# First phase of a diffusion backbone on one core: x transposed before it is modulated, shift and scale kept as columns, decay strips spread out by DMA

## The chip, the core and the metric

The kernel runs on one core of a Trainium2 chip. The metric is the device time of one launch in microseconds. The core has TensorE (PE; its weight loads are listed apart as PEld), VectorE (DVE), ScalarE (ACT), GpSimd (POOL) and SyncE (SP). SP, ACT and POOL each issue DMAs on a queue of their own; all queues share 16 DMA engines.

## What is computed

Two layers of a backbone over 512 latent tokens and 256 context tokens of width 1024: retention with four heads, then Fourier mixing, each followed by a mixture of experts. The change touches what stands ahead of the retention's projections: the modulated norm of all 768 tokens, and the decay weights of the heads.

```python
mx = jnp.split(silu(c) @ w_mod[i] + b_mod[i], 6)       # latent tokens: shift, scale, gate, ...
mc = jnp.split(silu(c_ctx) @ w_mod[i] + b_mod[i], 6)   # context tokens
hx = rmsnorm(x, norm_mix[i]) * (1 + mx[1]) + mx[0]
hc = rmsnorm(ctx, norm_mix[i]) * (1 + mc[1]) + mc[0]
# retention: log_g = log_sigmoid(decay_logit); the weight of key j for query i is
# exp(|i - j| * log_g), forward and backward each with a decay of its own per head
```

## The kernel before, in words

Everything is fp32; a product is made of three matmuls of a high and a low half (helper `three`). A phase is one block with a stream of instructions for each engine, written by hand and tied by semaphores; phases are separated by a barrier of all engines.

`phase_first` has to leave `hTh` and `hTl`, high and low half of the modulated tokens, transposed: eight blocks of 128 channels by 768 tokens. Its parts, by engine:

- SP loads `c`, the identity, then the part of `w_mod` for shift and scale in eight chunks of 1 MB (L134, two chunks for each slice of 512 columns, four buffers `wm`), then the first head's weights (L139).
- PE turns `c` into columns (L147), multiplies the eight chunks (L156, 64 matmuls on two rows: latent and context), spreads the finished rows over all partitions (L166), and at the end transposes the modulated tokens (L176).
- ACT issues the loads of the distance table, bias, six token blocks and the norm row, makes `silu(c)` (L192) and the decay exponentials (L206 to L209, for each head), sums squares (L217), copies the spread rows to `md` (L221) and rounds the transposed tokens to `hTh` (L227).
- DVE makes the log decays (L253 to L266), the strips of each head (L277 to L282, 128 rows of 1536), adds the bias to a row (L271), multiplies scale and norm (L297), modulates six blocks of tokens (L304, L307) and makes the low half (L317).
- POOL stores the four strips (L238) and raises the mean square to the power of minus one half (L240).

`phase_heads` follows. Its loop over four heads begins on PE with the projections of the first head (L324 to L326); before a chunk's matmuls ACT makes its high half (L558) and DVE its low half (L673). Between weight chunks DVE also weighs rows of `w_mod` for later (L702), of which PE makes sums (L476) and POOL stores the result (L634). DVE rotates queries and keys (L730 to L733), and PE's fifth chunk waits for it. SP loads the head's strip (L448) far ahead of its use (L747).

Of the kernel before, what the change touches and what calls it, by code (L numbers as in the profile page):

```python
# [21 lines left out]
ALU = mybir.AluOpType  # L22
# [3 lines left out]
P = 128  # L26
# [14 lines left out]
STRIPS = XR + CR  # L41
H = 512
# [49 lines left out]
def phase_first(nc, a, scr, ident, minus_half, cT, hTh, hTl, raw):  # L92

    SL = 2 * D // H
    NCH = 2 * SL
    EW = 2 * XR + 2 * CR
    with ExitStack() as ctx:  # L100
        sb, sem, banks = alloc(nc, ctx, "first")
        crow, csilu = sb("crow", [2 * KT, P]), sb("csilu", [2 * KT, P])
        wm = sb("wm", [P, 4, 4, H])
        brow = sb("brow", [2, 2 * D])
        dist, dl = sb("dist", [P, EW]), sb("dl", [P, 2 * HEADS])
        t = sb("t", [P, 8, 2 * HEADS])
        ex, strip = sb("ex", [P, EW]), sb("strip", [P, HEADS, STRIPS])
        xt = sb("xt", [P, NTOK, D])
        md, nm, junk = sb("md", [P, 4, D]), sb("nm", [P, D]), sb("junk", [P, D])
        ss, rs = sb("ss", [P, NTOK]), sb("rs", [P, NTOK])  # L110
        pm, pc, pT = banks("pm", 2), banks("pc", 1)[0], banks("pT", 4)
        s_c, s_id, s_b, s_dist, s_dl = (sem(n) for n in ("c_in", "id_in", "b_in", "dist_in", "dl_in"))
        w_in = [sem(f"w_in{i}") for i in range(NCH)]
        s_silu, s_cT, s_cTs, half_ok = sem("c_silu"), sem("c_transposed"), sem("cT_ready"), sem("minus_half")
        chunk_used, row_ready, md_row = sem("chunk_used"), sem("row_ready"), sem("mod_row_on_all_partitions")
        dv, lg, e_ready, strip_ready = sem("dve_steps"), sem("log_decay"), sem("exps_ready"), sem("strip_ready")
        s_exp, strip_out = sem("exp_abs"), sem("strip_out")
        x_in = [sem(f"x_in{i}") for i in range(NTOK)]
        md_in, nm_in, sq, ms, rs_ready = sem("mod_rows_spread"), sem("norm_row_in"), sem("squares"), sem("mean_square"), sem("rs_ready")
        w1_in = sem("head_weights_in")  # L120
        h_ready, tr, hi, lo = sem("h_ready"), sem("transposed"), sem("hi_ready"), sem("lo_ready")
        w_view = a["w_mod"][0].rearrange("(b k p) n -> b p k n", p=P, k=4)
        with nc.Block() as block:

            @block.sync
            def _(sp):
# [3 lines left out]
                for c in range(NCH):  # L130
                    if c >= 4:

                        sp.wait_ge(chunk_used, c - 3)
                    sp.dma_start(wm[:, c % 4], w_view[c % 2, :, :, (c // 2) * H:(c // 2 + 1) * H]).then_inc(w_in[c], 16)  # L134

# [7 lines left out]
            @block.tensor  # L143
            def _(pe):
                pe.wait_ge(s_id, 16)
                pe.wait_ge(s_silu, 1)
                pe.transpose(pc[:, 0:2 * KT], csilu[:], ident[0:2 * KT, 0:2 * KT]).then_inc(s_cT, 1)  # L147
                pe.wait_ge(s_cTs, 1)
                for c in range(NCH):
                    sl = c // 2  # L150
                    if c % 2 == 0 and sl >= 2:
                        pe.wait_ge(row_ready, sl - 1)
                    pe.wait_ge(w_in[c], 16)
                    for k in range(4):
                        kk = (c % 2) * 4 + k
                        mm = pe.matmul(pm[sl % 2][0:2, :], cT[:, kk:kk + KT + 1:KT], wm[:, c % 4, k, :],  # L156
                                       start=kk == 0, stop=kk == KT - 1)
                    mm.then_inc(chunk_used, 1)

                for sl in range(SL):  # L160
                    pe.wait_ge(row_ready, sl + 1)
                    for s in range(2):
                        n = 2 * sl + s
                        if n >= 4:
                            pe.wait_ge(md_in, n - 3)
                        pe.matmul(pT[n % 4][:, :], ident[0:2, s:s + 1].to_broadcast([2, P]), brow[:, sl * H:(sl + 1) * H],  # L166
                                  start=True, stop=True).then_inc(md_row, 1)
                pe.wait_ge(md_in, 2 * SL)
                for tb in range(NTOK):
                    pe.wait_ge(h_ready, tb + 1)  # L170
                    for half in range(2):
                        n = 2 * tb + half
                        if n >= 4:
                            pe.wait_ge(lo, n - 3)
                        for k in range(4):
                            ins = pe.transpose(pT[n % 4][:, k * P:(k + 1) * P],  # L176
                                               xt[:, tb, (4 * half + k) * P:(4 * half + k + 1) * P], ident[:])
                        ins.then_inc(tr, 1)

            @block.scalar  # L180
            def _(act):
                act.dma_start(dist[:], a["distances"]).then_inc(s_dist, 16)
                act.dma_start(brow[0:1, :], a["b_mod"][0:1, 0:2 * D]).then_inc(s_b, 16)
                act.dma_start(brow[1:2, :], a["b_mod"][0:1, 0:2 * D]).then_inc(s_b, 16)
                for tb in range(NTOK):
# [3 lines left out]
                act.dma_start(nm[:], a["norm_mix"][0:1, :].to_broadcast([P, D])).then_inc(nm_in, 16)  # L189
                act.preload_act_table(ACT.Silu)  # L190
                act.wait_ge(s_c, 32)
                act.activation(csilu[:], crow[:], ACT.Silu).then_inc(s_silu, 1)  # L192
                act.wait_ge(s_cT, 1)
                act.activation(cT[:], pc[:, 0:2 * KT], ACT.Copy).then_inc(s_cTs, 1)

# [3 lines left out]
                act.wait_ge(lg, 1)  # L199
                act.wait_ge(s_dist, 16)  # L200

                def exps(h):
                    if h:
                        act.wait_ge(strip_ready, h)
                    fwd, bwd = t[:, 7, h:h + 1], t[:, 7, HEADS + h:HEADS + h + 1]
                    act.activation(ex[:, 0:XR], dist[:, 0:XR], ACT.Exp, scale=fwd)  # L206
                    act.activation(ex[:, XR:2 * XR], dist[:, XR:2 * XR], ACT.Exp, scale=bwd)
                    act.activation(ex[:, 2 * XR:2 * XR + CR], dist[:, 2 * XR:2 * XR + CR], ACT.Exp, scale=fwd)
                    act.activation(ex[:, 2 * XR + CR:], dist[:, 2 * XR + CR:], ACT.Exp, scale=bwd).then_inc(e_ready, 1)  # L209

                for h in range(HEADS):
                    exps(h)
                for tb in range(NTOK):
# [4 lines left out]
                for n in range(2 * SL):  # L218
                    sl, s = n // 2, n % 2
                    act.wait_ge(md_row, n + 1)  # L220
                    act.activation(md[:, 2 * s + sl * H // D, sl * H % D:sl * H % D + H], pT[n % 4][:, :], ACT.Copy  # L221
                                   ).then_inc(md_in, 1)
                for tb in range(NTOK):
                    for half in range(2):
                        n = 2 * tb + half
                        act.wait_ge(tr, n + 1)
                        act.activation(hTh[:, 4 * half:4 * half + 4, tb * P:(tb + 1) * P],  # L227
                                       pT[n % 4][:, :].rearrange("p (k c) -> p k c", k=4), ACT.Copy).then_inc(hi, 1)

            @block.gpsimd  # L230
            def _(pool):
                pool.dma_start(dl[:], a["ret_decay"].rearrange("o a h -> o (a h)").to_broadcast([P, 2 * HEADS])
# [1573 lines left out]
```

## Time and profile before

| | us |
|---|---|
| median of 3 runs | 2065.03 (2063.86 to 2066.41) |
| the profiled execution | 2065.7 |
| its span, first to last instruction | 2063.9 |
| end of the first phase's last DVE instruction | 86.03 |
| PE busy in the span | 1899.6 (92%) |

The first phase takes the first 86 us; from about 91 us on PE has little idle time until the end. The page prints the share of busy time in 40 slices, so the first phase is less than two of them; it has to be read in stretches of its own. Times in the views below are microseconds from the span's start.

### The profile page before, as it was taken

How to read it: one execution, taken by the hardware profiler on the slowest of the kernel's cores; microseconds unless marked ns; L12 is line 12 of the kernel's file. 1: busy time of each engine (PE TensorE's matmuls, PEld its weight loads, DVE VectorE, ACT ScalarE, POOL GpSimd, SP SyncE). 2: the span in 40 equal slices, each digit the busy share in tenths (PEclk: the TensorE clock that was granted, in tenths of full speed). 3: DMA queues.
4: the chain of work that ended last, by engine and by line, in shares of the span. 5: the costliest groups of instructions: out<-in, count | busy, mean ns of one | idle time of the engine just before them, and what ended most of it. 6: DMA issues, size and time to landing. Idle time of an engine off the chain costs nothing. (4 is left out here: it accounts for less than half of the span.)

```text
span 2063.9 us, 26355 instructions
## 1 busy us (share of the span) xinstructions
PE 1899.6 (92%) x8522; PEld 1531.0 (74%) x8522; DVE 1557.1 (75%) x1515; ACT 1068.6 (52%) x988; POOL 184.1 (9%) x225
## 2 busy tenths in 40 slices
PE   6699999999969799999999999688899999999993
PEld 1477777786758668888888888577588888888882
DVE  4674856757442679999999999545798989898985
ACT  4313131221331357777777777432577777676762
POOL 0012322141210010000000000200100000000002
PEclk9599999999979799999999999798899999999997
DMA  9275556657363299999999998420999999999994
GB/s 365 90 237 156 195 193 202 204 163 251 104 255 96 89 398 400 387 398 393 395 390 392 394 395 331 173 84 37 405 394 385 396 389 394 396 394 397 388 385 152
DMA packets 137838, 600.71 MB, mean 291 GB/s; under 512 B 15375, under 2 KB 27575, under 8 KB 87500
## 3 DMA queue, kind: packets, MB, share of 16 engines
q1 hardware_dynamic: 113658, 516.88, 64.4%
q0 software_dynamic: 10896, 38.32, 5.7%
q10 hardware_dynamic: 13252, 45.11, 5.5%
q8 instruction: 17, 0.28, 0.1%
q14 instruction: 15, 0.12, 0.0%
HBM read 547.27 MB, written 52.99 MB: 291 GB/s over the span
## 5 line engine op out<-in xcount | busy, mean ns | idle before, releaser
L1297 DVE TENSOR_TENSOR moe_wl<-raw,moe_wh 128x2048 fp32r<-128x2048 f32 x388 | 874.4, 2288 | 79.6 <-ACT moe_wh L1211 74.4
L1211 ACT ACTIVATE moe_wh<-raw 128x2048 fp32r<-128x2048 f32 x388 | 718.9, 1909 | 145.6 <-PE moe_pg L326 103.2
L324 PE MATMUL moe_pg<-moe_wh,moe_xh 128*128 128x512 f32 x528 | 209.2, 396 | 3.3 <-DVE moe_xl L1303 1.6
L324 PE MATMUL heads_pj<-heads_wh,hTh 128*128 128x512 f32 (+1 forms) x512 | 197.5, 386 | 14.1 <-DVE heads_rt L733 8.0
L326 PE MATMUL moe_pg<-moe_wh,moe_xl 128*128 128x512 f32 x528 | 206.4, 391 | 0.0
L325 PE MATMUL moe_pg<-moe_wl,moe_xh 128*128 128x512 f32 x528 | 205.4, 389 | 0.0
L324 PE MATMUL moe_pu<-moe_wh,moe_xh 128*128 128x512 f32 x512 | 203.2, 397 | 0.0
L324 PE MATMUL moe_pd<-moe_wh,moe_hh 128*128 128x512 f32 x512 | 202.6, 396 | 0.0
L326 PE MATMUL moe_pu<-moe_wh,moe_xl 128*128 128x512 f32 x512 | 200.7, 392 | 0.0
L326 PE MATMUL moe_pd<-moe_wh,moe_hl 128*128 128x512 f32 x512 | 200.1, 391 | 0.0
L325 PE MATMUL moe_pu<-moe_wl,moe_xh 128*128 128x512 f32 x512 | 199.9, 390 | 0.0
L325 PE MATMUL moe_pd<-moe_wl,moe_hh 128*128 128x512 f32 x512 | 199.1, 389 | 0.0
L326 PE MATMUL heads_pj<-heads_wh,hTl 128*128 128x512 f32 (+1 forms) x512 | 193.5, 378 | 0.0
L325 PE MATMUL heads_pj<-heads_wl,hTh 128*128 128x512 f32 (+1 forms) x512 | 193.5, 378 | 0.0
L558 ACT ACTIVATE heads_wh<-head_raw 128x1024 fp32r<-128x1024 f32 x52 | 55.0, 1064 | 218.7 <-DMA head_raw<-in_ret_w_in_dram 218.6
L324 PEld LDWEIGHTS heads_pj<-heads_wh,hTh 128*128 128x128 f32 x512 | 96.9, 189 | 50.8 <-issue 15.7
L702 DVE SCALAR_TENSOR_TENSOR heads_macc<-head_raw,cT,heads_macc 128x512 f32<-128x512 f32 x140 | 112.2, 802 | 21.4 <-DMA head_raw<-in_w_mod_dram 17.2
L324 PEld LDWEIGHTS moe_pg<-moe_wh,moe_xh 128*128 128x128 f32 x528 | 99.5, 188 | 23.7 <-DVE moe_wl L1297 2.5
L326 PEld LDWEIGHTS moe_pg<-moe_wh,moe_xl 128*128 128x128 f32 x528 | 99.1, 188 | 21.4
L325 PEld LDWEIGHTS moe_pg<-moe_wl,moe_xh 128*128 128x128 f32 x528 | 99.3, 188 | 19.8
L326 PEld LDWEIGHTS moe_pu<-moe_wh,moe_xl 128*128 128x128 f32 x512 | 96.5, 188 | 20.9
L326 PEld LDWEIGHTS moe_pd<-moe_wh,moe_hl 128*128 128x128 f32 x512 | 96.1, 188 | 20.7
(298 smaller groups left out, 2816.2 us busy)
## 6 DMA issues: line engine op xcount, KB each, us to landing
raw<-in_moe_w_gate_dram SPq DMA_DIRECT2D x132, 1024.0 KB, 7.6
raw<-in_moe_w_up_dram SPq DMA_DIRECT2D x128, 1024.0 KB, 7.7
raw<-in_moe_w_down_dram SPq DMA_DIRECT2D x128, 1024.0 KB, 8.9
head_raw<-in_w_mod_dram SPq DMA_DIRECT2D x80, 512.0 KB, 4.5
ys_scr<-tok ACTq DMA_DIRECT2D x34, 512.0 KB, 8.4
head_raw<-in_ret_w_in_dram SPq DMA_DIRECT2D x32, 512.0 KB, 5.1
tok<-xs_scr ACTq DMA_DIRECT2D x32, 512.0 KB, 8.7
xs_scr<-heads_zero POOLq DMA_DIRECT2D x25, 512.0 KB, 7.2
```

Source lines behind the costliest of these rows:

```text
L324: pe.matmul(out, lhs[0], rhs[0], start=start, stop=False)
L325: pe.matmul(out, lhs[0], rhs[1], start=False, stop=False)
L326: return pe.matmul(out, lhs[1], rhs[0], start=False, stop=stop)
L558: act.activation(wh[:, cc], raw[:, slot], ACT.Copy).then_inc(hi, 1)
L702: ins = dve.scalar_tensor_tensor(macc[:, v % 2], raw[:, slot, k % 2], cT[:, k:k + 1], mbias[:] if k == 0 else macc[:, v % 2], ALU.mult, AL ...
L1211: act.activation(wh[:, c % RING:c % RING + 2], raw[:, c % RAW:c % RAW + 2], ACT.Copy).then_inc(hi, 1)
L1297: dve.tensor_tensor(wl[:, c % RING:c % RING + 2], raw[:, c % RAW:c % RAW + 2], f(wh[:, c % RING:c % RING + 2]), ALU.subtract).then_inc(lo, 1)
```

## The change

- **Loads.** ACT no longer loads the distance table of 128 rows and the spread norm row. POOL loads two rows of decay logits and, in eight pieces, one row of distances for four partitions (a head on each). The token loads are issued after `silu(c)`. The chunks of `w_mod` come in the order of slices 0, 2, 1, 3, so that shift and scale of the first 512 channels are there after four.
- **Tokens.** Each block is scaled by its own norm factor as soon as its squares are summed (`normed`), transposed by PE between the chunks' matmuls (`TOK_AFTER`), and copied to `xT`, half by ACT and half by DVE.
- **Shift and scale.** A finished row is transposed by PE, four times 2x128 (`ROW_AFTER`), to columns. For each of eight channel blocks ACT writes `hTh` with scale and shift per partition, DVE makes the same in fp32 (`hf`) and subtracts.
- **Decays.** DVE makes one row for each head, 4 x 1790, and POOL stores it. In the heads phase POOL writes each row 128 times to a buffer of row length 1791; read with row length 1790 it gives each partition a row shifted by one. SP reads the strip of a head in two DMAs.

```diff
+    SLICES = (0, 2, 1, 3)
+    ROW_AFTER, TOK_AFTER = {2: 0, 4: 1, 6: 2, 7: 3}, {2: (0,), 3: (1, 2), 4: (3, 4), 5: (5,)}
...
-                for sl in range(SL):
-                    pe.wait_ge(row_ready, sl + 1)
...
+                    if c in ROW_AFTER:
+                        transpose_row(ROW_AFTER[c])
+                    for tb in TOK_AFTER.get(c, ()):
+                        transpose_x(tb)
...
-                act.dma_start(dist[:], a["distances"]).then_inc(s_dist, 16)
...
+                    act.activation(hTh[:, k, 0:SEQ], xT[:, k, 0:SEQ], ACT.Identity, scale=scale[:, k, 0:1], bias=shift[:, k, 0:1])
+                    act.activation(hTh[:, k, SEQ:], xT[:, k, SEQ:], ACT.Identity, scale=scale[:, k, 1:2], bias=shift[:, k, 1:2]
+                                   ).then_inc(hi, 1)
...
+                def low_part(k):
+                    if k >= 2:
+                        dve.wait_ge(lo, k - 1)
+                    own.inc(dve.tensor_scalar(hf[:, k % 2, 0:SEQ], xT[:, k, 0:SEQ], scale[:, k, 0:1], shift[:, k, 0:1],
+                                              ALU.mult, ALU.add))
+                    own.inc(dve.tensor_scalar(hf[:, k % 2, SEQ:], xT[:, k, SEQ:], scale[:, k, 1:2], shift[:, k, 1:2],
+                                              ALU.mult, ALU.add))
+                    own.after(dve)
+                    dve.wait_ge(hi, k + 1)
+                    dve.tensor_tensor(hTl[:, k], hf[:, k % 2], f(hTh[:, k]), ALU.subtract).then_inc(lo, 1)
...
+                            sp.wait_ge(strips_made, 16 * HEADS)
+                            shifted = scr["strips"][bass.ds(h, 1), P - 1:P - 1 + P * VEC].rearrange("o (p q) -> (o p) q", q=VEC)
+                            sp.dma_start(strip[:, 0:XR], shifted[:, 0:XR]).then_inc(strip_in, 16)
+                            sp.dma_start(strip[:, XR:], shifted[:, XV:XV + CR]).then_inc(strip_in, 16)
...
+                for h in range(HEADS):
+                    pool.dma_start(scr["strips"][h:h + 1].rearrange("o (p q) -> (o p) q", q=VEC + 1)[:, 0:VEC],
+                                   scr["decays"][h:h + 1].to_broadcast([P, VEC])).then_inc(strips_made, 16)
```

PE's stream at the start of the first phase before. `first_pm` are the banks that the chunks' products are summed in; a row with x8 is two chunks (the trace has two matmuls for each of these):

```order
L147 MATMUL first_pc0<-ident,first_csilu 128x16
L156 MATMUL first_pm0<-first_wm,cT 2x512 x8
L156 MATMUL first_pm1<-first_wm,cT 2x512 x8
L156 MATMUL first_pm0<-first_wm,cT 2x512 x8
L156 MATMUL first_pm1<-first_wm,cT 2x512 x8
L166 MATMUL first_pT0<-first_brow,ident 128x512
L166 MATMUL first_pT1<-first_brow,ident 128x512
L166 MATMUL first_pT2<-first_brow,ident 128x512
L166 MATMUL first_pT3<-first_brow,ident 128x512
```

and now, from the first two chunks on. `first_pr` holds a row of shift or scale transposed, `first_pT` tokens transposed:

```order
L186 MATMUL first_pm0<-first_wm,cT 2x512 x8
L186 MATMUL first_pm1<-first_wm,cT 2x512 x4
L165 MATMUL first_pr0<-ident,first_brow 128x2 x4
L175 MATMUL first_pT0<-ident,first_xt 128x128 x4
L175 MATMUL first_pT1<-ident,first_xt 128x128 x4
```

The transposes of rows and tokens have moved from behind all eight chunks to between them, here behind the third.

DVE at the end of the first phase, before, from the last row of scale on (`first_md` is shift and scale on all partitions, `first_xt` the tokens):

```order
L271 TENSOR_TENSOR first_brow<-first_pm1,first_brow 2x512
L293 TENSOR_SCALAR first_ss<-first_ss 128x6
L297 SCALAR_TENSOR_TENSOR first_md<-first_md,first_nm 128x1024 x2
L304 SCALAR_TENSOR_TENSOR first_xt<-first_xt,first_rs,first_md 128x1024
L307 TENSOR_TENSOR first_xt<-first_xt,first_md 128x1024
```

and now, from the fourth block of low halves on (`first_hf` is a block in fp32, `first_brow` the rows, `first_shift` and `first_scale` the columns):

```order
L326 TENSOR_SCALAR first_hf<-first_xT,first_scale,first_shift 128x512
L328 TENSOR_SCALAR first_hf<-first_xT,first_scale,first_shift 128x256
L332 TENSOR_TENSOR hTl<-first_hf,hTh 128x768
L288 TENSOR_TENSOR first_brow<-first_pm0,first_brow 2x512
L295 COPY first_shift<-first_pr0 128x8
L288 TENSOR_TENSOR first_brow<-first_pm1,first_brow 2x512
L298 SCALAR_TENSOR_TENSOR first_scale<-first_pr1,first_ncol 128x8
```

The third and fourth row now stand behind four blocks of low halves on DVE, and four more blocks stand behind them.

POOL at the start of the heads phase before (`xs_scr` is a buffer in memory that is filled with zeros):

```order
L620 MEMSET heads_ones 128x1
L621 MEMSET heads_zero 128x128
L622 MEMSET heads_mbias 128x512
L628 DMA xs_scr<-heads_zero 1024x1x128
L629 UNCONDITIONAL_BRANCH
```

and now (`strips_scr` are the strips in memory, `decays_scr` the rows that they are made from):

```order
L673 MEMSET heads_ones 128x1
L674 MEMSET heads_zero 128x128
L675 MEMSET heads_mbias 128x512
L682 DMA strips_scr<-decays_scr 128x1790 x4
L684 DMA xs_scr<-heads_zero 1024x1x128
L685 UNCONDITIONAL_BRANCH
```

Four DMAs, each of 128 rows of 1790, stand ahead of what POOL issued first, on the same queue.

## Rows read from the trace of the kernel before

**Rows 1.** Windows: busy us of PE, PEld, DVE, ACT, POOL (instructions); granted clock; DMA; GB/s

```profile
0.00:17.70 17.70, 0.28 (x1) 0.18 (x1) 4.34 (x26) 3.52 (x6) 1.06 (x6) 1.00 0.90 310
17.70:48.00 30.30, 30.21 (x64) 5.55 (x64) 17.43 (x18) 17.21 (x23) 1.63 (x3) 1.00 1.04 396
48.00:60.50 12.50, 11.99 (x17) 4.35 (x16) 1.51 (x4) 7.30 (x14) 1.89 (x2) 0.59 0.32 119
60.50:86.10 25.60, 11.78 (x48) 9.41 (x48) 24.34 (x26) 7.30 (x13) 0.00 (x0) 0.50 0.00 1
...
90.80:94.60 3.80, 3.80 (x9) 3.03 (x10) 3.23 (x3) 1.40 (x2) 0.00 (x0) 0.50 0.85 250
...
104.00:121.00 17.00, 17.00 (x89) 13.87 (x88) 12.88 (x23) 3.09 (x4) 1.34 (x3) 1.00 0.76 246
```

**Rows 2.** Timeline of PE, DVE, ACT: start, us, instructions, [idle time before and its end]

```profile
17.74 30.40 PE L156 MATMUL first_pm<-first_wm,cT 128*2 128x512 f32 x64 [7.00 <-DMA first_wm<-in_w_mod_dram]
48.08 11.91 PE L166 MATMUL first_pT<-first_brow,ident 2*128 2x512 f32 x16
65.74 1.94 PE L176 MATMUL first_pT<-ident,first_xt 128*128 128x128 f32 x8 [5.75 <-DVE first_xt L307]
...
90.76 0.79 PE L324 MATMUL heads_pj<-heads_wh,hTh 128*128 128x512 f32 x1 [6.08 <-DVE heads_wl L673]
...
85.34 0.69 DVE L317 TENSOR_TENSOR hTl<-first_pT,hTh 128x512 fp32r<-128x512 f32 x1 [0.16 <-ACT hTh L227]
...
8.47 0.31 ACT L192 ACTIVATE first_csilu<-first_crow 16x128 f32<-16x128 f32 x1 [1.27 <-DMA first_crow<-in_c_ctx_dram]
```

**Rows 3.** Windows of line 156: PE busy and matmuls before and after the clock rose

```profile
17.70:22.90 5.20, 5.16 (x7) 0.83 (x8) 1.00 1.03 410
22.90:48.00 25.10, 25.05 (x59) 4.72 (x57) 1.00 1.05 393
```

**Rows 4.** Lines 176, 468 (transposes) and 799: ns min/median/max, first and last start

```profile
L176 PE MATMUL first_pT<-ident,first_xt x48: 417/421/477, 65.7 to 84.3; 128*128 128x128 f32 x48
...
L468 PE MATMUL heads_pS<-ident,heads_qk x64: 270/272/273, 164.3 to 528.8; 128*128 128x128 f32 x64
...
L799 DVE TENSOR_SCALAR heads_og<-heads_og,heads_mv x16: 545/548/1358, 211.3 to 570.5; 128x512 f32<-128x512 f32 x16
```

**Rows 5.** DMA view: first chunk (KB, us to landing), two queues from 10 to 17

```profile
first_wm<-in_w_mod_dram SPq DMA_DIRECT2D x1, 1024.0 KB, 15.5
...
q10 hardware_dynamic: 518, 1.88, 65.8%
q1 hardware_dynamic: 519, 1.03, 37.9%
```

**Rows 6.** Groups by line and form, DVE and ACT: busy us, mean ns, idle before

```profile
L281 DVE TENSOR_TENSOR first_strip<-first_ex 128x896 f32<-128x896 f32 x4 | 4.4, 1092 | 0.1
...
L282 DVE TENSOR_TENSOR first_strip<-first_ex 128x640 f32<-128x640 f32 x4 | 3.3, 825 | 0.1
...
L271 DVE TENSOR_TENSOR first_brow<-first_pm,first_brow 2x512 f32<-2x512 f32 x4 | 2.6, 672 | 0.0
...
L1618 ACT ACTIVATE mix_th<-mix_traw,mix_rs 128x512 fp32r<-128x512 f32 x4 | 2.9, 724 | 5.6 <-POOL mix_rs L1542 3.4 <-PE mix_pU L326 2.3
```

**Rows 7.** Timeline of the first head, DVE, PE and POOL, 104 to 125

```profile
104.06 0.06 DVE L714 MEMSET heads_pad<- 1x1 f32 x1
...
124.21 0.42 DVE L733 TENSOR_TENSOR heads_rt<-heads_pj,heads_rope 128x256 f32<-128x256 f32 x1
...
113.45 1.02 PE L476 MATMUL heads_pS<-heads_macc,heads_ones 128*1 128x512 f32 x2
...
117.10 0.54 POOL L634 DMA_DIRECT2D mod_scr<-heads_mout  x1 [28.17 <-DVE heads_mout L720]
```

**Rows 8.** DMA view: a strip stored (48.4 to 53.2), then POOL's queue (188 to 197)

```profile
strips_scr<-first_strip POOLq DMA_DIRECT2D x1, 768.0 KB, 4.6
...
q0 software_dynamic: 632, 2.29, 97.0%
```

More of the change, by code:

```diff
@@ L104, in phase_first @@
         brow = sb("brow", [2, 2 * D])
[L105 to L109, printed above, removed]
+        shift, scale, ncol = sb("shift", [P, KT, 2]), sb("scale", [P, KT, 2]), sb("ncol", [P, KT, 1])
+        dist, ex = sb("dist", [HEADS, 2 * VEC]), sb("ex", [HEADS, 2 * VEC])
@@ L198, in _, with squares @@
                 act.activation(t[:, 1, :], t[:, 0, :], ACT.Exp, scale=-1.0).then_inc(s_exp, 1)
[L199 to L213, printed above, removed]
+                def squares(tb):
                     act.wait_ge(x_in[tb], 16)
@@ L217, in _ @@
                     act.activation(junk[:], xt[:, tb, :], ACT.Square, accum_out=ss[:, tb:tb + 1]).then_inc(sq, 1)
[L218 to L222, printed above, removed]
-                for tb in range(NTOK):
[L224 to L228, printed above, removed]
+                squares(0)
@@ new lines, in _ @@
+                squares(1)
+                act.wait_ge(lg, 1)
+                act.wait_ge(s_dist, 16 * 8)
+                for s in range(4):
+                    part = slice(OFF[s], OFF[s] + (XV if s < 2 else CV))
+                    last = act.activation(ex[:, part], dist[:, part], ACT.Exp, scale=t[:, 7, s % 2:s % 2 + 1])
+                last.then_inc(e_ready, 1)
+                for tb in range(2, NTOK):
+                    squares(tb)
+                for tb in range(NTOK):
+                    act.wait_ge(tr, 2 * tb + 1)
+                    act.activation(xT[:, 0:4, tb * P:(tb + 1) * P], pT[2 * (tb % 2)][:, :].rearrange("p (k c) -> p k c", k=4),
+                                   ACT.Copy).then_inc(copied_a, 1)
@@ new lines, in _ @@
+                dve.wait_ge(s_b, 32)
+                mean(0)
+                row(0)
+                mean(1)
+                normed(0)
+                mean(2)
+                normed(1)
+                mean(3)
+                normed(2)
+                copy_T(0)
+                decays()
+                mean(4)
+                normed(3)
+                copy_T(1)
+                row(1)
+                mean(5)
+                normed(4)
+                copy_T(2)
+                normed(5)
@@ new lines, in _ @@
+                dve.wait_ge(s_ncol, 1)
+                column(0)
+                for tb in range(3, NTOK):
+                    copy_T(tb)
+                column(1)
+                dve.wait_ge(columns, 2)
+                dve.wait_ge(copied_a, NTOK)
+                dve.wait_ge(copied_d, NTOK)
+                for k in range(4):
+                    low_part(k)
+                row(2)
+                column(2)
+                row(3)
+                column(3)
+                dve.wait_ge(columns, 4)
@@ L322, in three @@
+                for k in range(4, KT):
+                    low_part(k)
 def three(pe, out, lhs, rhs, start, stop):
```

206 lines of the change are left out of this document (110 added, 96 removed).

## The prediction, made before the changed kernel was run

> **What bounds the kernel now.** I read the stretches of the first phase first, since the page's slices are too wide for it, then PE's timeline, then the DMAs that PE waits for. Until 17.7 us PE does nothing but one transpose, and the DMA engines are busy for 90% of that time [rows 1]: PE waits for the first chunk of `w_mod` [rows 2]. From 17.74 it runs 64 matmuls without a gap, 30.40 us, and ends at 48.1 [rows 2]. Then a tail follows in which hardly anything overlaps: 12 us in which PE spreads rows and ACT copies them, and 25.6 us in which DVE is busy for 24.34 with modulating and splitting and the others follow it, while the DMA engines stand still (1 GB/s) [rows 1]. DVE's last instruction ends at 86.03 [rows 2]. The first matmul of the heads starts at 90.76 [rows 2]; from 104 on PE is busy all the time [rows 1]. So all of the first 86 us is on the path, in three parts: the wait for the first chunk (17.7), the chunks (30.4), the tail (37.9). What is saved there is saved in the whole, unless the heads lose it.
>
> The clock matters in two places. The matmuls start at half speed: the first seven take 5.16 us, the others 0.425 us each (25.05 us for the 59 that the second window counts) [rows 3]; a chunk is 8 of them, 3.4 us at 2.4 GHz, and 5.6 us for the very first. In the tail the granted clock is 0.50, which is 1.2 GHz, and still 0.50 in the first 3.8 us of the heads [rows 1].
>
> **The start.** The changed kernel takes 1.5 MB of distances and the spread norm row off ACT's queue, and issues the token loads only after `silu(c)`. Today the first chunk is issued at 2.1 and takes 15.5 us to land, because the two queues share the engines packet by packet: from 10 to 17, ACT's queue (q10) moved 1.88 MB and SP's (q1) 1.03 MB, with as many packets [rows 5]; that is 0.27 and 0.15 MB per us, 0.42 together. A 0.79 MB store without much beside it landed in 4.6 us [rows 8], of which the bytes need 1.9; the rest, 2.7, I take as fixed, 1.0 ahead of the bytes and 1.7 behind. Alone the first chunk would land at 2.1 + 2.7 + 2.5 = 7.3; with tokens beside it all the time at 2.1 + 2.7 + 7.1 = 11.9. Today `c` is there at 8.47, behind the distances [rows 2]; without them I put `silu` at about 3.9 and the first token bytes at 4.6 (an estimate). By then 1.5 us x 0.42 = 0.63 MB are in, the other 0.42 MB take 2.8 us, and the chunk lands at 9.1. ACT issues six token loads ahead of the copy of `cT`, and is through by about 7.5, so the chunk is what PE waits for. **PE starts at 9.1, not 17.7.** The second chunk lands when 2.1 MB have passed at 0.15 beside the tokens, at about 16.3; after that the DMA engines have only chunks to move and stay ahead of PE. The distances now come by ten small loads of POOL, which has nothing else to do; they are needed after the log decays, at about 15, and a delay of some us there would only use up slack on DVE.
>
> **The chunks.** PE works in this order: the first chunk until 14.7, a wait until 16.3, then five more chunks with the transposes of six token blocks and of two rows between them. A transpose takes 272 ns at 2.4 GHz against 421 at 1.2 [rows 4], and eight in a row start 0.11 apart: 1.0 us a block. So 16.3 + 5 x 3.4 + 6 x 1.0 + 2 x 0.5 for the rows = 40.3. DVE has to scale the blocks in time: two `mean`, `normed` of 1024 columns (0.8 to 1.1 us from the 0.55 of 512 [rows 4]), copies like the 0.67 of line 271 [rows 6], and once the decays on four partitions, four operations of about 1.2 us (1.09 for 896 columns, now 1023 [rows 6]). By my count its second row add ends about 1 us before PE asks for it; I add 1 us for this and the hand-overs: **the sixth block is transposed at 41.3.**
>
> **The end.** The order on DVE decides it. It copies the last block (0.7) and makes a column (0.2): 42.2. Then come four low halves. One is a `tensor_scalar` of 512 columns (0.55 [rows 4]), one of 256 (0.27 to 0.55; I take 0.41) and a subtraction of 768, between 0.83 for 640 and 1.09 for 896 [rows 6], 0.96; with the usual overlap of neighbours 1.8 us (1.6 to 2.1). ACT's part, 0.72 for 512 columns [rows 6] and less for 256, about 1.1 a block, runs beside it and ahead of it: nothing, and if it were late, DVE would wait for `hi`, at most 0.7 us in the first block. So four blocks: 49.4. Only then does DVE add the third row (0.7, 50.1). PE has finished the seventh chunk at 45 and waits for this row, because its transposes stand ahead of the eighth chunk. They take 0.5; the eighth chunk runs from 50.6. PE was idle for five us by then: 3.4 us at 2.4 GHz, up to 6.8 at 1.2; I take 5.6 as for the first chunk, which also started from idle: 56.2. Fourth row 0.8, transposes 0.5, column 0.3, and four more low halves, 7.2: **the phase ends at 65.0**, 21.0 us before 86.03. The saving is 8.6 at the start, and 12.4 in what follows.
>
> Here a rule of the Trainium skill can be put beside a row. The row: a `tensor_scalar` of 512 fp32 columns takes 548 ns [rows 4], where one result per cycle would be near 0.68, as a copy or add of 512 (0.67 [rows 6]). VectorE: DVE Perf Modes, section "Mode 2×_2P — use both read ports for one tensor", says that such an operation with source and destination in SBUF makes two results a cycle. By the page's 0.96 GHz and its start-up of some 150 cycles I estimate 0.42 for 512 columns and 0.29 for 256. The phase would then end about 1.9 us sooner, at 63. The trace agrees only half with it, so the sum above goes by the row.
>
> **The heads.** POOL now issues four DMAs from memory to memory, 0.92 MB each, at the very start of the heads (3.7 MB). Nothing in the trace copies memory to memory. Nearest rows: a strip stored, 0.79 MB in 4.6 us, some 0.4 MB per us; and POOL's queue alone for 9 us, 2.29 MB at 97% of the engines, 0.26 MB per us [rows 8]. So they keep the engines busy for 9 to 14 us, exactly when SP loads rows of `w_mod` for DVE. Packets are shared one by one, and theirs may be long, so SP's loads can get a quarter or so of the engines until then. PE does not need these loads directly at first: its first sum starts at 113.45, while the row is ready at 104.06 [rows 7], 9.4 us of cover. But DVE works in order, and its rotations, which PE's fifth chunk needs, end only at 124.63 [rows 7], with PE never idle there; the cover at that place is about one us. I count a delay of 3 to 4 us on DVE at the start, of which half is made up by then: 2.5 us lost on PE (0 if the loads catch up, 12 if the copies go half as fast). The strip of a head is loaded in two DMAs instead of one, long before its use: nothing. The barrier and the slow first 3.8 us of the heads stay as they are: nothing, or 1.8 gained if the clock did not fall.
>
> **The sum.** 21.0 - 2.5 = 18.5 us. From the profiled execution, 2065.7 (span 2063.9), this makes 2047.2; it lies 0.7 above the median of 2065.03, so against the median I say 2047.
>
> **Rivals.**
> - *Shorter still.* The eighth chunk runs at 2.4 GHz, the low halves at the lower bound, and the heads lose nothing: 2.2 + 1.6 + 2.5 more, 2041. For it: each is a bound that a row allows. Against: all have to come together.
> - *The heads take more back.* The copies run half as fast, or their long packets shut SP out for longer; DVE is 5 to 12 us late at the rotations: 2050 to 2057. For it: one us of cover [rows 7]. Against: 9.4 us of cover at the first sum, and the loads run at 85% of the engines for only part of that time [rows 1].
> - *The clock stays low.* The chunks are now cut up by waits and transposes. If PE ran at 1.2 GHz throughout, the five chunks would cost 17 us more, the transposes 0.15 x 48 = 7, the eighth chunk 1.2, less 2 us of waiting that this would fill: the phase ends at 88, and with the heads' 2.5 the result is 2065 + 2 + 2.5, about 2069, or 2066 if the heads lose nothing: no change that can be told. For it: while PE spread the rows, matmul after matmul, the granted clock fell (0.59 from 48 to 60.5 [rows 1]). TensorE: Matmul & The Clock Gate, section "HAM oscillation — how this bites in real kernels", describes kernels whose PE starts cold after each wait for data; by it this case would come about. Against: the chunks themselves held the clock for 25 us [rows 3], and the waits between them are short.
> - *Slower: POOL stands behind its own copies.* POOL stores a row of `w_mod` at 117.10 [rows 7], waits for it to land and only then makes rotated keys; that store is queued behind the four copies and the zeros, 4.2 MB. At 0.15 MB per us or more they are through in time. Below that every us is a us of PE: at 0.06 MB per us they last 70 us, until 159, and POOL is some 40 late: 2065.7 - 21 + 40 = 2085. For it: all 128 rows of a copy read the same 7 KB, which no row here does from memory to memory. The point from which it costs more than it brings is about 0.085 MB per us. Against: POOL's queue has moved three times that [rows 8].
>
> **How the numbers follow.** 2047, from 2043 to 2051, has a chance of 0.54; shorter still (2038 to 2043) 0.18; more taken back (2051 to 2059) 0.18; clock low 0.04; slower 0.06. The range from 2038 to 2059 leaves out the last two, and a little at each end. What a measurement of this kernel can tell from no change is about 0.2%, 4 us. Faster by more than that: 0.54 + 0.18 + 0.18 = 0.90; within it 0.04; slower 0.06.
>
> **What would show it.** The first matmul of line 186 near 9; DVE's second `normed` and the six blocks done near 41; PE idle for about five us ahead of the third row's transposes, with the granted clock after it; the first phase's last DVE instruction near 65 and the first matmul of the heads 4.7 later; POOL's four copies landing within 15 us, and PE's idle time in the first head under 4 us. It is wrong if PE waits between the chunks for `normed` or for rows, if the low halves take over 2.1 us each, or if PE waits for the rotations by more than 12.

## The result and the profile after

| | us |
|---|---|
| the changed kernel, median of 20 runs | 2058.95 (2054.98 to 2063.83) |
| the kernel before, 20 runs beside it | 2063.63 (2059.74 to 2068.84) |
| ratio of the two, 95% interval | 0.9982 (0.9974 to 0.9990) |
| forecast | 2047 (2038 to 2059), 18 us below the time before |

The change brings 0.18%, some 4 us (4.7 between the medians), which is at the edge of what can be told from no change and a quarter of the 18 us forecast; the median lies at the very end of the forecast range. The profiled execution of the changed kernel took 2063.8 (span 2062.2), 4.9 more than its median, so the two traces are compared stretch by stretch and not by their ends.

The windows of the changed kernel by stage (columns as in [rows 1]) answer to [rows 1]:

```profile
0.00:7.40 7.40, 0.38 (x2) 0.29 (x3) 0.32 (x2) 2.85 (x5) 5.67 (x15) 1.00 0.60 197
7.40:16.50 9.10, 5.43 (x8) 0.79 (x8) 3.66 (x25) 4.30 (x8) 0.57 (x1) 1.00 1.04 396
16.50:42.20 25.70, 23.18 (x88) 7.95 (x88) 13.58 (x23) 9.68 (x16) 5.84 (x6) 1.00 0.97 341
42.20:52.10 9.90, 4.63 (x17) 1.45 (x16) 8.00 (x15) 5.49 (x9) 0.00 (x0) 1.00 0.01 3
52.10:59.00 6.90, 6.44 (x12) 1.36 (x12) 0.57 (x2) 0.00 (x0) 0.00 (x0) 0.51 0.00 0
59.00:68.70 9.70, 0.98 (x6) 0.33 (x4) 7.89 (x14) 4.90 (x8) 0.00 (x0) 0.67 0.00 0
...
73.40:79.40 6.00, 5.98 (x14) 4.78 (x15) 3.29 (x3) 1.47 (x2) 0.31 (x1) 0.50 0.99 317
...
104.00:110.10 6.10, 1.27 (x11) 1.07 (x9) 4.11 (x7) 3.60 (x5) 0.51 (x1) 1.00 0.83 285
110.10:117.00 6.90, 5.77 (x14) 4.55 (x15) 5.75 (x16) 0.00 (x0) 4.89 (x8) 0.51 0.39 133
```

The first phase, the first six rows, has the stages that were forecast: the first chunk, the wait for the second, chunks with transposes between them, four low halves while PE waits, the eighth chunk at half speed (granted clock 0.51), four more low halves. From 42 to 69 the DMA engines stand still. The heads then start at half speed for 6.0 us, where [rows 1] shows 3.8 before. The last two rows are new: before, PE was busy for all 17 us from 104 on [rows 1]; now it is busy for 1.27 of 6.10 us, and the next 6.90 run at half speed.

PE's timeline, and DVE's at the end of the first phase (columns as in [rows 2]):

```profile
7.42 5.43 PE L186 MATMUL first_pm<-first_wm,cT 128*2 128x512 f32 x8 [3.15 <-DMA first_wm<-in_w_mod_dram]
16.54 3.60 PE L186 MATMUL first_pm<-first_wm,cT 128*2 128x512 f32 x8 [3.68 <-DMA first_wm<-in_w_mod_dram]
22.62 3.60 PE L186 MATMUL first_pm<-first_wm,cT 128*2 128x512 f32 x8 [2.49 <-DMA first_wm<-in_w_mod_dram]
...
42.21 1.09 PE L175 MATMUL first_pT<-ident,first_xt 128*128 128x128 f32 x8
43.24 3.60 PE L186 MATMUL first_pm<-first_wm,cT 128*2 128x512 f32 x8
52.56 0.58 PE L165 MATMUL first_pr<-ident,first_brow 2*128 2x2 f32 x4 [5.72 <-DVE first_brow L288]
53.07 6.49 PE L186 MATMUL first_pm<-first_wm,cT 128*2 128x512 f32 x8
...
73.42 0.79 PE L374 MATMUL heads_pj<-heads_wh,hTh 128*128 128x512 f32 x1 [12.67 <-DVE heads_wl L729]
...
51.83 0.67 DVE L288 TENSOR_TENSOR first_brow<-first_pm,first_brow 2x512 f32<-2x512 f32 x1
...
67.71 0.96 DVE L332 TENSOR_TENSOR hTl<-first_hf,hTh 128x768 fp32r<-128x768 f32 x1
```

PE starts at 7.42 (17.74 before [rows 2]), has the sixth block done at 43.3, and waits 5.72 us for the third row, which DVE adds only after its four low halves. DVE ends at 68.67 (86.03 before), the heads' first matmul starts at 73.42 (90.76 before): 17.3 us sooner.

The first head, DVE and then PE; it answers to [rows 7]:

```profile
86.88 0.75 DVE L758 SCALAR_TENSOR_TENSOR heads_macc<-head_raw,cT,heads_mbias 128x512 f32<-128x512 f32 x1 [10.19 <-DMA head_raw<-in_w_mod_dram]
...
95.48 0.06 DVE L770 MEMSET heads_pad<- 1x1 f32 x1
...
109.68 0.41 DVE L786 TENSOR_TENSOR heads_rt<-heads_pj,heads_rope 128x256 f32<-128x256 f32 x1
...
111.23 0.77 PE L374 MATMUL heads_pj<-heads_wh,hTh 128*128 128x512 f32 x1 [5.95 <-DVE heads_rt L789]
```

DVE stands for 10.19 us before its first product with a row of `w_mod`. That product starts 13.5 us after the heads' first matmul, against 3.9 before; the first row is summed 22.1 us after it (13.3 before), and the rotations begin 36.3 after it (26.7). PE then waits 5.95 us for them. The two lines of before that these are compared with:

```profile
94.66 0.75 DVE L702 SCALAR_TENSOR_TENSOR heads_macc<-head_raw,cT,heads_mbias 128x512 f32<-128x512 f32 x1 [0.64 <-DMA head_raw<-in_w_mod_dram]
...
117.42 0.41 DVE L730 TENSOR_TENSOR heads_rt<-heads_pj,heads_rope 128x256 f32<-128x256 f32 x1
```

The landing of SP's loads is what DVE's first wait ends with. The DMA view from 70.5 to 76 (KB each, median us from issue to landing) shows what DVE waited for:

```profile
strips_scr<-decays_scr POOLq DMA_DIRECT2D x4, 895.0 KB, 12.7
head_raw<-in_w_mod_dram SPq DMA_DIRECT2D x3, 512.0 KB, 16.0
```

and the same view from 78 to 86 what the two queues moved (packets, MB, share of the engines):

```profile
q0 software_dynamic: 299, 1.86, 69.7%
q1 hardware_dynamic: 294, 0.57, 28.2%
```

SP's loads take 16.0 us; before, those issued from 88 to 104 took 6.3:

```profile
head_raw<-in_w_mod_dram SPq DMA_DIRECT2D x6, 512.0 KB, 6.3
```

POOL's queue (q0) and SP's (q1) pass the same number of packets, 299 and 294, but POOL's are 6.2 KB on average and SP's 1.9, so SP gets 0.07 MB per us. The Trainium skill says how that comes about in DMA: Bandwidth & Descriptors, section "Queues, rings and completion order": each engine takes turns between the queues that have work, packet by packet. The trace agrees, by these two counts.

To compare runs I use two points of PE's timeline: the heads' first matmul, and the first transposed queries and keys, behind the rotations (90.76 [rows 2] and 164.3 [rows 4] before). Between them lie 73.5 us before, and 83.4 in the changed kernel:

```profile
156.85 1.03 PE L521 MATMUL heads_pS<-ident,heads_qk 128*128 128x128 f32 x8
```

So 9.9 of the 17.3 us are lost in this one stretch. Theory A: the copies hold up SP's loads, DVE is late, and PE waits and then runs at half speed. Against it stand three rivals: the loss belongs to the new first phase or to the shorter way into the heads; it lies in the later heads (the strip in two DMAs); or it is the length of the packets, not the number of bytes.

### The profile page after: what moved, and what is told of

Read it like the earlier page. It is cut to its first block and busy times, and to the rows that moved or that the text cites. A ratio compares the mean times of both kernels' runs of the same rounds, so it can differ in the third digit from the quotient of the medians.

```text
span 2062.2 us, 26396 instructions
## 1 busy us (share of the span) xinstructions
PE 1894.2 (92%) x8523; PEld 1529.3 (74%) x8523; DVE 1543.3 (75%) x1522; ACT 1060.6 (51%) x979; POOL 193.9 (9%) x240
## 5 line engine op out<-in xcount | busy, mean ns | idle before, releaser
L374 PE MATMUL heads_pj<-heads_wh,hTh 128*128 128x512 f32 (+1 forms) x512 | 199.8, 390 | 28.1 <-DVE heads_rt L789 14.5
L376 PEld LDWEIGHTS moe_pg<-moe_wh,moe_xl 128*128 128x128 f32 x528 | 99.1, 188 | 21.4
L376 PEld LDWEIGHTS heads_pj<-heads_wh,hTl 128*128 128x128 f32 x512 | 98.1, 192 | 18.9
```

The costliest lines, as they stand in the source:

```text
L374: pe.matmul(out, lhs[0], rhs[0], start=start, stop=False)
L376: return pe.matmul(out, lhs[1], rhs[0], start=False, stop=stop)
```

## The experiments

Runs 1 to 4 and 6 to 8 start from the changed kernel, run 5 from the kernel before. Times are medians beside runs of the kernel before on the same chip (2064.40 for runs 1, 2, 6 and 7, 2063.66 for 3, 4, 5 and 8). The changed kernel itself was not among them: a difference from it is one from its median of 2058.95, which was taken beside 2063.63.

**1. The copies in the first phase.**

```diff
                 pool.dma_start(scr["decays"], vec[:]).then_inc(vec_out, 16)
                 pool.wait_ge(vec_out, 16)
+                for h in range(HEADS):
+                    pool.dma_start(scr["strips"][h:h + 1].rearrange("o (p q) -> (o p) q", q=VEC + 1)[:, 0:VEC],
+                                   scr["decays"][h:h + 1].to_broadcast([P, VEC])).then_inc(scr["made"], 16)
```

The same loop is taken out of the heads; SP waits for the copies where it did.

> POOL issues the four copies in the first phase, right behind the store of the decays (about 43 us), where the DMA engines stand still until 70. Theory A (the copies at the start of the heads shut SP's loads of w_mod out): these loads land 4 to 6 us after their issue again, DVE's first product is about 5 us after the first matmul of the heads (13.5 in the changed kernel, 3.9 before), the rotations begin about 27 us after it (36.3 and 26.7), PE's wait of 5.95 us ahead of its fifth chunk and the half speed behind it are gone, and 9 to 10 us come back: 2049 (2047 to 2051). Rival (the loads are late for another reason, such as the shorter first phase, or the loss lies in the later heads): 2057 to 2060.

Measured: 2050.91 (2050.11 to 2052.08), ratio 0.9935 (0.9919 to 0.9950). PE's two points, and DVE's first product:

```profile
73.14 0.79 PE L379 MATMUL heads_pj<-heads_wh,hTh 128*128 128x512 f32 x1 [12.68 <-DVE heads_wl L732]
...
147.58 1.03 PE L527 MATMUL heads_pS<-ident,heads_qk 128*128 128x128 f32 x8
...
77.22 0.75 DVE L761 SCALAR_TENSOR_TENSOR heads_macc<-head_raw,cT,heads_mbias 128x512 f32<-128x512 f32 x1 [0.81 <-DMA head_raw<-in_w_mod_dram]
```

74.4 us between the points instead of 83.4, DVE's first product 4.1 us after the first matmul, no wait of PE ahead of the rotations and no fall of the clock behind it: theory A holds, and 8.0 us come back by the medians (9.7 by the ratios to the kernel before, 0.9982 and 0.9935). From 78.9 to 130 PE is busy throughout, at a granted clock of 1.00:

```profile
78.90:130.00 51.10, 51.10 (x239) 40.47 (x238) 38.17 (x59) 7.02 (x8) 8.52 (x13) 1.00 0.73 239
```

The copies themselves were through at 58, ten us before the phase ends. Alone, they moved 3.67 MB in 14.6 us:

```profile
q0 software_dynamic: 576, 3.67, 87.2%
```

**2. The same bytes in short packets.**

```diff
-                    pool.dma_start(scr["strips"][h:h + 1].rearrange("o (p q) -> (o p) q", q=VEC + 1)[:, 0:VEC],
-                                   scr["decays"][h:h + 1].to_broadcast([P, VEC])).then_inc(strips_made, 16)
+                    to = scr["strips"][h:h + 1].rearrange("o (p q) -> (o p) q", q=VEC + 1)
+                    for q in range(0, VEC, VEC // 5):
+                        pool.dma_start(to[:, q:q + VEC // 5], scr["decays"][h:h + 1, q:q + VEC // 5].to_broadcast([P, VEC // 5])
+                                       ).then_inc(strips_made, 16)
```

> The copies stay at the start of the heads and move the same bytes, but each in five DMAs of 358 columns: packets of 1432 bytes instead of 7160. If the queues share an engine packet by packet, so that the length of the others' packets sets SP's share (2048 of 9208 bytes now, 2048 of 3480 then), the first loads of w_mod land 7 us sooner and most of the loss is gone: 2052 (2050 to 2054). If it is the number of bytes that counts, it changes nothing: 2059.

Measured: 2059.99 (2058.48 to 2068.54), ratio 0.9982 (0.9968 to 0.9995): nothing gained. The queues from 78 to 90, and PE's two points:

```profile
q0 software_dynamic: 739, 2.12, 60.1%
q1 hardware_dynamic: 747, 1.45, 40.6%
```

```profile
73.19 0.79 PE L374 MATMUL heads_pj<-heads_wh,hTh 128*128 128x512 f32 x1 [12.68 <-DVE heads_wl L731]
...
159.39 1.03 PE L521 MATMUL heads_pS<-ident,heads_qk 128*128 128x128 f32 x8
```

The packets were shorter (2.9 KB on average in these 12 us, more than the 1.4 of a piece), the counts are about equal again, and SP got 0.12 MB per us instead of 0.07. But the copies stayed beside SP's loads for longer, and the stretch is 86.2 us, even 2.8 longer. The rule on turns holds; what I had taken from it, that SP's share decides the loss, does not. The run does not part length and bytes cleanly, since the pieces were also slower: both queues together moved 0.28 MB per us from 70.4 to 94.6, until the last pieces landed, against 0.32 in the changed kernel from 70.6 to 88.4. That DVE's chain needs the last of several loads, which comes when nearly all bytes of both queues are through, fits this run; runs 3 and 4 test it.

**3. One copy at the start, the others a head ahead of their use.** POOL copies head 0 at the start of the heads, and head h + 1 ahead of the zeros late in head h.

```diff
+                copy_strip(0)
...
+                    copy_strip(h + 1)
                     for b in range(XZ):
```

> POOL issues only the first head's copy at the start of the heads, and in each head the next one's, ahead of the zeros late in the head (one more than is needed at the end, and one more row of decays stored). Theory (what counts is how many bytes stand beside SP's first loads of w_mod): 0.92 MB hold them up by some 3 us instead of 12, of which about 1 is covered: 2 to 3 us lost instead of 10, 2052 (2050 to 2054). Rival (one copy in that place is enough to make DVE late by the full amount, or the copies in the later heads cost as much as they save): 2057 to 2060.

Measured: 2051.35 (2050.10 to 2053.12), ratio 0.9939 (0.9926 to 0.9952).

```profile
72.87 0.79 PE L375 MATMUL heads_pj<-heads_wh,hTh 128*128 128x512 f32 x1 [12.68 <-DVE heads_wl L734]
...
147.73 1.03 PE L522 MATMUL heads_pS<-ident,heads_qk 128*128 128x128 f32 x8
```

74.9 us: the first copy costs next to nothing in the stretch, and the copies late in a head nothing that shows in the time (0.4 us above run 1).

**4. Eight copies.** The second four go to rows that nothing reads.

```diff
-                for h in range(HEADS):
+                for h in range(2 * HEADS):
```

> Eight copies instead of four at the start of the heads, the second four into rows that nothing reads. Theory (PE's loss is the time that the copies share with SP's loads, less a small cover): 3.7 MB more, at the 0.21 to 0.28 MB per us that the copies have shown, cost 13 to 17 us more: 2074 (2071 to 2078). Rival (only the first three loads are held up, and DVE makes up the rest): 2061 to 2065. POOL's first store of a mod row stands behind all eight; if they are through by 109 us, this costs nothing more.

Measured: 2071.41 (2062.88 to 2076.75), ratio 1.0033 (1.0018 to 1.0048), 12.5 above the changed kernel.

```profile
13.88 6.38 PE L186 MATMUL first_pm<-first_wm,cT 128*2 128x512 f32 x8 [9.67 <-DMA first_wm<-in_w_mod_dram]
...
75.06 0.79 PE L374 MATMUL heads_pj<-heads_wh,hTh 128*128 128x512 f32 x1 [12.67 <-DVE heads_wl L729]
...
169.81 1.03 PE L521 MATMUL heads_pS<-ident,heads_qk 128*128 128x128 f32 x8
```

94.7 us. With no copy, one, four and eight at that place the stretch is 74.4, 74.9, 83.4 and 94.7 long. From the first copy on each costs 2.8 us, about what 0.92 MB take at the 0.32 MB per us that both queues moved together in the changed kernel (2.9); only the first is covered.

**5. The decays alone.** The first phase of the kernel before, with only the strips changed: decays on four partitions, copies at the start of the heads.

```diff
-                act.dma_start(dist[:], a["distances"]).then_inc(s_dist, 16)
...
-                strips(0)
-                strips(1)
...
+                decays()
```

> The first phase of the kernel before (rows spread by PE, tokens modulated ahead of their transposes, slices in order), with only the strips changed: decays on four partitions, the four copies at the start of the heads. Theory (the copies cost about 10 us wherever the first phase ends, and what the first phase wins by this part is the 1.5 MB of distances that no longer stand ahead of the first chunk): the heads start 7 to 8 us sooner than before, and lose 9 to 10 at the rotations: 2064 + 2 = 2066 (2063 to 2068). Rival (the loss in the heads comes from the new first phase and not from the copies): 2056 to 2058.

Measured: 2072.34 (2069.64 to 2075.27), ratio 1.0044 (1.0031 to 1.0058): slower than before by 8.7.

```profile
15.77 14.61 PE L158 MATMUL first_pm<-first_wm,cT 128*2 128x512 f32 x27 [7.50 <-DMA first_wm<-in_w_mod_dram]
...
88.61 0.79 PE L318 MATMUL heads_pj<-heads_wh,hTh 128*128 128x512 f32 x1 [6.09 <-DVE heads_wl L673]
...
172.02 1.03 PE L465 MATMUL heads_pS<-ident,heads_qk 128*128 128x128 f32 x8
```

83.4 us again, with the first phase of before: the loss does not come from the new first phase or from the shorter way into the heads. Run 1 keeps the strip in two DMAs and is rid of the loss, so it belongs to the copies. What I had wrong is the gain ahead of it. Without the distances the token loads go out at 1.7 on ACT's queue, and the first chunk lands at 15.6; the heads start 2.1 sooner than in the first trace of before, not 7 to 8 (and no sooner than the 88.8 of a later trace of before, run 9). In the changed kernel the tokens are issued after `silu(c)`, from 2.8 on, and the first chunk lands at 7.3.

**6. The third row first.** DVE adds the third row ahead of the first low half and the fourth behind the second.

```diff
-                for k in range(4):
-                    low_part(k)
                 row(2)
+                low_part(0)
+                low_part(1)
+                row(3)
+                low_part(2)
                 column(2)
-                row(3)
+                low_part(3)
                 column(3)
```

> DVE adds the third row ahead of the first low half, not behind the fourth, and the fourth row behind the second low half; all else stays. Theory (PE's wait of 5.72 us and the eighth chunk at half speed, 6.49 us, stand on the path only because the row add is queued behind four low halves): PE runs from the last block's transposes into the seventh and eighth chunk without a gap, DVE's 13 us of work follow each other, and the first phase ends near 60.5 instead of 68.67: 2051 (2049 to 2053). Rival (DVE alone sets the end of the phase, or the heads give back what they get sooner because the copies last as long): 2056 to 2059.

Measured: 2053.39 (2050.62 to 2058.27), ratio 0.9950 (0.9932 to 0.9968). The timeline of PE, then DVE's last low half:

```profile
43.04 3.60 PE L186 MATMUL first_pm<-first_wm,cT 128*2 128x512 f32 x8
46.57 0.40 PE L165 MATMUL first_pr<-ident,first_brow 2*128 2x2 f32 x4
46.90 3.60 PE L186 MATMUL first_pm<-first_wm,cT 128*2 128x512 f32 x8
...
67.38 0.79 PE L376 MATMUL heads_pj<-heads_wh,hTh 128*128 128x512 f32 x1 [15.71 <-DVE heads_wl L731]
...
61.67 0.96 DVE L332 TENSOR_TENSOR hTl<-first_hf,hTh 128x768 fp32r<-128x768 f32 x1
```

The wait and the half speed are gone: the eighth chunk takes 3.60 instead of 6.49. DVE ends at 62.63 instead of 68.67, not at 60.5, since it now waits 2.27 us for the fourth row, which I had placed one low half too early. The heads still lose 10 us (83.6 between the points), and 5.6 us remain of the 6.0 in the time.

**7. Both edits.**

> Both edits together: copies in the first phase and the third row added first. If the two losses are separate, they add up: 2059 - 10 - 8 = 2041 (2038 to 2044). If the copies, which then end about where the first phase ends, reach into the heads: up to 2 us more, 2043.

Measured: 2041.73 (2040.96 to 2043.25), ratio 0.9891 (0.9873 to 0.9909), 17.2 below the changed kernel: the two edits add up (8.0 and 5.6 alone). The 3.6 beyond their sum are not explained; in the traces the heads start 5.5 sooner and the stretch is 9.0 shorter (74.4 us), some 14.5 together.

**8. The tokens on SP's queue.** On top of 7, SP issues two token loads behind each of its second, third and fourth chunk, and the fourth row moves behind the third low half.

```diff
+                    for tb in ((), (0, 1), (2, 3), (4, 5))[c] if c < 4 else ():
+                        src = (a["x"][0, tb * P:(tb + 1) * P, :] if tb < NX
+                               else a["ctx"][0, (tb - NX) * P:(tb - NX + 1) * P, :])
+                        sp.dma_start(xt[:, tb, :], src).then_inc(x_in[tb], 16)
```

> Copies in the first phase and third row first, as in the run before, and two more edits: the token loads are issued by SP between its first four chunks (two behind the second, third and fourth each) instead of on ACT's queue beside them, and the fourth row is added behind the third low half. Theory (PE's waits for the second and third chunk, some 3.4 and 2.5 us, are there because the tokens' packets share the engines with the chunks): the second chunk lands before the first is multiplied, the sixth block is transposed near 37 to 38 instead of 43, the first phase ends near 55 instead of 62.6: 2035 (2033 to 2037). Rival (DVE's scaling of the blocks or the decays are late then, or the copies reach into the heads): 2039 to 2042.

Measured: 2037.99 (2035.43 to 2040.15), ratio 0.9872 (0.9856 to 0.9888), the fastest of all, 21 us below the changed kernel; its interval overlaps that of 7.

```profile
10.23 12.63 PE L192 MATMUL first_pm<-first_wm,cT 128*2 128x512 f32 x24 [5.88 <-DMA first_wm<-in_w_mod_dram]
...
38.92 1.09 PE L181 MATMUL first_pT<-ident,first_xt 128*128 128x128 f32 x8
```

Three chunks run without a gap and the sixth block is done at 40.0 instead of 43.3, although the first chunk came 2.8 us later in this execution. The phase ends at 57.8, not near 55. The difference is as large as the delay of the first chunk; that an earlier chunk would have brought all of it back is not shown, as the next two would have had to be there too.

**9. Both kernels again**, two executions each, for the later heads.

> The kernel before, unchanged, profiled again, to see which parts of the difference hold from one execution to the next. Theory (the start of the first phase and the first head are fixed, the rest is scatter): 90.8 us to the heads' first matmul and 73.5 from there to the first transposed queries, both within 0.5 us but for the landing of the first chunk; from there to the output projection 433.7, within 1.5. Rival (the later heads really take 3 us less than in the changed kernel): 433.7 here, 436.8 in every execution of the changed kernel.

> The changed kernel, unchanged, profiled again. Theory (copies beside SP's loads are the whole systematic loss; the 3 us lost in the later heads and the 2 us after them were this execution's clock): 83.4 us from the heads' first matmul to the first transposed queries again, then 433 to 435 instead of 436.8. Rival (the strip in two DMAs, or the later DMAs' places, cost each head about 1 us): 436.8 again.

> The kernel before, a third execution: as in the second, 73.5 and 433.7, within 0.5 and 1.5.

> The changed kernel, a third execution: 83.4, then 433 to 435 if the later loss was scatter, 436.8 if it belongs to the change.

The start of the heads' first matmul, the stretch, and from its end to the first matmul of the output projection, in us:

| | whole time | heads start | stretch | later heads |
|---|---|---|---|---|
| before, three executions | 2065.7, 2064.6, 2064.3 | 90.8, 88.8, 89.3 | 73.5, 73.6, 74.3 | 433.7, 435.6, 436.3 |
| changed, three executions | 2063.8, 2061.0, 2057.4 | 73.4, 73.5, 71.8 | 83.4, 83.4, 85.1 | 436.8, 434.4, 434.7 |

The old kernel scatters more than I had expected, by 2 us at the start and 2.6 in the later heads. The start gains 16.7 on average and the stretch loses 10.2. The later heads are equal (435.2 and 435.3): the 3 us that the first pair of traces showed there are scatter, and the strip in two DMAs costs nothing. At the output projection 6.4 are left; the medians say 4.7. The stages from there to the end scatter by some 4 us in these executions, so where that last 1.7 goes is not settled.

## Why the prediction was wrong

- **The failed step is "The heads": 2.5 us lost.** It is 10. The duration of the copies was near, if short: 9 to 14 us of busy engines and landing within 15 were forecast; alone they took 14.6 (run 1), beside SP's loads 17.7 from the first issue to the last landing. The sharing by packets and SP's share of about a quarter were right (28.2%). Wrong was the next step, "a delay of 3 to 4 us on DVE at the start, of which half is made up by then". DVE's first product came 9.6 us later, and at the rotations all 9.6 were still there. SP issues its next loads only behind that product (it waits for `m_first`; the next load of `w_mod` is issued 14.9 us after the heads' first matmul, 5.3 before), so all that follows moves with it. While the two queues keep the engines busy here, the bytes of one are added to the time of the other, 2.8 us for each 0.92 MB from the second copy on. The cover of about one us at the rotations [rows 7] was read rightly (one copy is free, the second is not), and the bound of 12 us that stood beside the 2.5 was the better value. It is the rival "The heads take more back", with DVE 5 to 12 us late at the rotations (9.6 measured), and a longer first phase on top of it, which is why 2058.95 lies above that rival's 2050 to 2057.
- **What PE loses** is not the wait alone: 5.95 us idle, and behind it 6.9 us at half speed, 2.7 of them lost (the distance to the trace before shrinks from 10.2 at 111 us to 7.5 at 117). Another 1.0 is lost ahead of the wait (the distance is 17.3 at the heads' first matmul and 16.3 at the end of the fourth chunk), where the half speed lasts 6.0 us instead of the 3.8 that the prediction left as they are. That part is not the copies': run 1 has 5.8 us of it, and its stretch is 74.4, not 73.5. In run 1, where the wait is gone, the granted clock stays at 1.00 from 78.9 on.
- **The first phase: 21.0 forecast, 17.3 measured** (16.7 on average). The first chunk was forecast to start at 9.1 and did at 7.42; the second chunk at 16.3, measured 16.54. Then a wait of 2.49 us ahead of the third chunk was missed: I had let the tokens be through by then, but the last of them landed at 21.8: their queue had 65% of the engines' time from 7.4 to 16.5 and 35% from there on. That puts the sixth block at 43.3 instead of 41.3. The eighth chunk took 6.49 instead of 5.6. Together with 0.5 us in the first low halves these are 3.4 of the 3.7 by which DVE ended late (68.67 against 65.0).
- **The start** was worth less than the 8.6 booked for it. In run 4 the first chunk happened to land 6.5 us later, and the heads started only 1.6 later, since the next two chunks then cost a wait of 0.69 us in all (3.68 and 2.49 in the first profile). Run 8 took the cause of these waits away.
- **Right:** PE's wait for the third row (5.72, about five forecast), its cause (run 6), and the low halves. A 512-column `tensor_scalar` took 543 ns, one of 256 took 407, a subtraction of 768 took 958; 0.55, 0.41 and 0.96 were put in:

```profile
L332 DVE TENSOR_TENSOR hTl<-first_hf,hTh 128x768 fp32r<-128x768 f32 x8 | 7.7, 958 | 1.3 <-ACT hTh L238 1.1
L326 DVE TENSOR_SCALAR first_hf<-first_xT,first_scale,first_shift 128x512 f32<-128x512 f32 x8 | 4.3, 543 | 0.1
L328 DVE TENSOR_SCALAR first_hf<-first_xT,first_scale,first_shift 128x256 f32<-128x256 f32 x8 | 3.3, 407 | 0.0
```

  The Trainium skill's rule of two results per cycle (VectorE: DVE Perf Modes, section "Mode 2×_2P — use both read ports for one tensor") fits the slope: 256 more columns took 136 ns, and by the Trainium skill's 0.96 GHz I estimate 133. It is the fixed part of this form, some 270 ns, that made my estimate by the Trainium skill too low.
- **The other rivals.** The clock did not stay low in the chunks (1.00 from 16.5 to 42.2). In runs 1, 3 and 6 the second chunk, behind a wait of 2.3 to 3.6 us, took 5.29 us at a lower granted clock (0.64 from 16.6 to 21.4), and PE's wait for the third chunk was shorter by about as much. POOL's own store was not held up: even behind eight copies, which had landed by 105.5, it went out at 123.4, as soon as its row was ready.

## What to carry to other kernels

In these runs a transfer that was moved into a busy stretch cost its bytes, not its share: where a chain waits for the last of several loads, add the whole duration of the other queue's transfer to it, and subtract only what cover the trace shows at the first wait behind it. Before such a transfer is placed, look for a stretch in which the engines stand still; here one lay some 28 us earlier. An in-order engine that holds a short instruction behind a long block can make the engine that waits pay twice: here the row add behind four low halves cost PE 5.72 us idle, and then a chunk of 6.49 instead of 3.60 us at half speed.

## What the runs showed of the hardware that was not expected

- A DMA from memory to memory whose 128 rows all read the same 7 KB moved 3.67 MB in 14.6 us with the engines to itself (87.2% busy), 0.25 MB per us. Beside SP's loads each 0.92 MB added only 2.8 us.
- Rows of 1432 bytes travelled in packets of two and three rows (run 2: 320 packets of 2864 and 640 of 4296 bytes); rows of 7160 bytes went one to a packet.
- The same start of the first phase, on the same inputs, had its first chunk multiplied from 7.42 to 7.82 on in eight executions and from 13.88 on in a ninth (run 4), with SP and ACT issuing within 0.1 us of the times of the first.
- A wait of PE of about 2 us between slices of the heads lets the clock fall in some executions and not in others. It fell behind waits of 1.79 and 2.07 us (the second and third execution of the kernel before) and 2.09 (the first of the changed one, at 355.9), and it held behind waits of 2.05 (the first before) and 2.36 (run 3). The first four us behind the wait of 2.09 held 10 matmuls, those behind the wait of 2.05 held 17:

```profile
355.50:359.50 4.00, 3.88 (x10) 3.06 (x11) 3.96 (x8) 0.00 (x0) 3.86 (x4) 0.57 0.00 0
```

```profile
362.30:366.30 4.00, 3.91 (x17) 3.19 (x18) 3.96 (x8) 0.00 (x0) 3.88 (x4) 1.00 0.00 0
```
